# Final norm with loads by pairs of tiles and stores between them; 64-column products in halves of the array

### Which function is being tuned?

```python
# RWKV-7 mixing, 4 heads of 64; the kernel does it in chunks of 128 tokens, per tile t
s = s * w_t - sk[..., None] * (kk_t * a_t) + v_t[..., None] * k_t ;  y_t = s @ r_t
...
x = x + hier_moe(rmsnorm(x, p['norm_ffn']), p)      # top-2 of 16 experts for each token
return rmsnorm(x, norm_final), new

def rmsnorm(x, w):
    y = x32 * lax.rsqrt(jnp.mean(x32 * x32, axis=-1, keepdims=True) + NORM_EPS)
    return (y * w).astype(x.dtype)
```

### What does the change do?

In the prompt stage two groups of products with 64 columns (and the 128-column product that opens their sum) are each written as two products, one for each half of the output rows. In the final norm the wait values are made for five groups of tiles (0-1, 2-3, 4-5, 6-7, 8) and are all read into registers before the first load; stores of tiles 0, 1 and 2 are put between loads; VectorE takes the squares of tiles 0 to 2, with one root for the three; ScalarE takes those of tiles 3 to 8, with a root for each.

```diff
+TILE_GROUPS = 5
...
                 for j in range(2):
-                    o = ps[:, 5, j * P:j * P + P]
-                    pe.matmul(o, KR[t % 2][:, j, 0, :], Z[:, j, :], start=True, stop=False)
+                    for i in (lo, hi):
+                        pe.matmul(ps[i, 5, j * P:j * P + P], KR[t % 2][:, j, 0, i], Z[:, j, :], start=True, stop=False)
                     for x in range(2):
-                        last = pe.matmul(o[:, 64 * x:64 * x + 64], MR[:, 2 * j + x, 0, :], tokV[:, j, 64 * x:64 * x + 64],
-                                         start=False, stop=x == 1)
+                        for i in (lo, hi):
+                            last = pe.matmul(ps[i, 5, j * P + 64 * x:j * P + 64 * x + 64], MR[:, 2 * j + x, 0, i], tokV[:, j, 64 * x:64 * x + 64],
+                                             start=False, stop=x == 1)
...
                 for h in range(H):
-                    last = pe.matmul(ps[:, 5, 256 + h * HC:256 + h * HC + HC], TFC[:, h, :], XC[:, h // 2, 64 * (h % 2):64 * (h % 2) + 64],
-                                     start=True, stop=True)
+                    for i in (lo, hi):
+                        last = pe.matmul(ps[i, 5, 256 + h * HC:256 + h * HC + HC], TFC[:, h, i], XC[:, h // 2, 64 * (h % 2):64 * (h % 2) + 64],
+                                         start=True, stop=True)
...
+        groups = [range(t, min(t + 2, TILES)) for t in range(0, TILES, 2)]
+        own = 3
+        junk_v = zg_flat[:, 3 * D:4 * D]
...
-                for t in range(TILES):
-                    landed = [sp.value_load(route.landed[0:1, t, r:r + 1], min_val=16, max_val=16 * SLOTS // RING) for r in range(RING)]
+                landed = [[sp.value_load(route.landed[0:1, i, r:r + 1], min_val=16, max_val=16 * SLOTS // RING) for r in range(RING)]
+                          for i in range(TILE_GROUPS)]
+
+                def sums_in(i):
                     for r in range(RING):
-                        sp.wait_ge(out_y[r], landed[r])
-                    sp.dma_start(x[t][0:n[t]], sum_rows[t * P:t * P + n[t], :]).then_inc(x_in[t], 16)
-                for t in range(TILES):
+                        sp.wait_ge(out_y[r], landed[i][r])
+                    for t in groups[i]:
+                        sp.dma_start(x[t][0:n[t]], sum_rows[t * P:t * P + n[t], :]).then_inc(x_in[t], 16)
+
+                def rows_back(t):
                     sp.wait_ge(f.y, t + 1)
                     dst = O["y_prompt"][0, t * P:t * P + P, :] if t < NT else O["y_sample"].rearrange("b t d -> (b t) d")
                     sp.dma_start(dst, x[t][0:n[t]]).then_inc(f.out, 16)
+
+                sums_in(0)
+                sums_in(1)
+                rows_back(0)
+                rows_back(1)
+                sums_in(2)
+                sums_in(3)
+                rows_back(2)
+                sums_in(4)
+                for t in range(3, TILES):
+                    rows_back(t)
...
                 act.wait_ge(f.ones, 1)
-                for a, b in pairs_of_tiles:
-                    for t in range(a, b):
-                        act.wait_ge(x_in[t], 16)
-                        act.activation(junk[0:n[t]], x[t][0:n[t]], ACT.Square, accum_out=ssq[0:n[t], 0, t:t + 1])
-                        act.drain()
-                    act.activation(ssq[:, 1, a:b], ssq[:, 0, a:b], ACT.Ln, scale=1.0 / D, bias=NORM_EPS)
+                act.wait_ge(f.sq, own)
+                act.activation(ssq[:, 1, 0:own], ssq[:, 0, 0:own], ACT.Ln, scale=1.0 / D, bias=NORM_EPS)
+                act.drain()
+                act.activation(ssq[:, 0, 0:own], ssq[:, 1, 0:own], ACT.Exp, scale=-0.5).then_inc(f.rstd, 1)
+                for t in range(own, TILES):
+                    act.wait_ge(x_in[t], 16)
+                    act.activation(junk[0:n[t]], x[t][0:n[t]], ACT.Square, accum_out=ssq[0:n[t], 0, t:t + 1])
                     act.drain()
-                    act.activation(ssq[:, 0, a:b], ssq[:, 1, a:b], ACT.Exp, scale=-0.5).then_inc(f.rstd, 1)
+                    act.activation(ssq[:, 1, t:t + 1], ssq[:, 0, t:t + 1], ACT.Ln, scale=1.0 / D, bias=NORM_EPS)
+                    act.drain()
+                    act.activation(ssq[:, 0, t:t + 1], ssq[:, 1, t:t + 1], ACT.Exp, scale=-0.5).then_inc(f.rstd, 1)
...
                 dve.wait_ge(f.w, 16)
+                for t in range(own):
+                    dve.wait_ge(x_in[t], 16)
+                    if t:
+                        dve.wait_ge(f.sq, t)
+                    dve.scalar_tensor_tensor(junk_v, x[t], 1.0, x[t], ALU.mult, ALU.mult, accum_out=ssq[:, 0, t:t + 1]).then_inc(f.sq, 1)
                 for t in range(TILES):
                     dve.wait_ge(x_in[t], 16)
-                    dve.wait_ge(f.rstd, t // 2 + 1)
+                    dve.wait_ge(f.rstd, 1 if t < own else t - own + 2)
```

More of the change, by code:

```diff
@@ L62 @@
 MOE_SEMS = "g0 g1 g2 d0 d1 d2 r0 r1 r2 r3 st ix xg xTp xT gu silu he hT down acc y0 y1 y2 y3".split()
-FIN_SEMS = "w x0 x1 x2 x3 x4 x5 x6 x7 x8 ones rstd y out lastT lastM lastR lastW".split()
+FIN_SEMS = "w x0 x1 x2 x3 x4 x5 x6 x7 x8 ones sq rstd y out lastT lastM lastR lastW".split()
 GATE_PE = {"columns": 1, "transposes": 2, "sums": 3, "rows": 4}
@@ L68 @@
 ROWS_SLOT, SLOTS, RING = 32, 96, 4
-RESIDUAL_AT, ROUTE_SIZE = 2496, 504
+RESIDUAL_AT, ROUTE_SIZE = 2496, 488
+TILE_GROUPS = 5
 SPARE = ROWS_SLOT * RING
@@ L1350, in build @@
                       weight=F.sb("slot_weights", P, TABLE), first=F.sb("first_slot", P, NE + 4, dt=U32),
-                      last=F.sb("last_slot_of_token", P, TILES), landed=F.sb("landed_for_tile", 1, TILES, RING, dt=U32))
+                      last=F.sb("last_slot_of_token", P, TILES), landed=F.sb("landed_for_tiles", 1, TILE_GROUPS, RING, dt=U32))
         h2_rows = nc.dram_tensor("h2_rows", [NTOK + SPARE, D], F32, kind="Internal").ap()
@@ L3045, in experts @@
         last_max = T.sb("last_slot_of_tile", TILES, 1)
-        ring_at, by_ring = T.sb("ring_offsets", 1, TILES, RING), T.sb("landed_sums", 1, TILES, RING)
+        ring_at, by_ring = T.sb("ring_offsets", 1, TILE_GROUPS, RING), T.sb("landed_sums", 1, TILE_GROUPS, RING)
+        last_of = T.sb("last_slot_of_group", 1, TILE_GROUPS)
         x_in = [f[f"x{t}"] for t in range(TILES)]
         ssq = T.sb("final_ssq", P, 2, TILES)
-        pairs_of_tiles = [(t, min(t + 2, TILES)) for t in range(0, TILES, 2)]
+        groups = [range(t, min(t + 2, TILES)) for t in range(0, TILES, 2)]
+        own = 3
+        junk_v = zg_flat[:, 3 * D:4 * D]
         n = [P] * NT + [NS]
@@ L3289, in _ @@
                 dve.wait_ge(f.lastR, 1)
+                dve.tensor_reduce(last_of[:, 0:NT // 2], ps[0:1, 5, 0:NT].rearrange("p (i b) -> p i b", b=2), AX_X, ALU.max)
+                dve.tensor_copy(last_of[:, NT // 2:], ps[0:1, 5, NT:TILES])
                 dve.drain()
-                dve.tensor_tensor(by_ring[:], ring_at[:], bc(ps[0:1, 5, 0:TILES], 2, RING), ALU.add)
+                dve.tensor_tensor(by_ring[:], ring_at[:], bc(last_of[:], 2, RING), ALU.add)
                 dve.drain()
```

### What did one profiled run look like?

One profiled execution on the slowest core, in us unless ns is written; L12 is line 12 of the kernel. 1 busy time (PEld: TensorE's weight loads), 2 busy tenths in 40 slices (PEclk: granted clock), 3 DMA queues, 4 the chain that ended last, 5 costly groups with the idle time before them and its releaser, 6 DMA issues. The chain is left out here.

```text
span 1229.3 us, 31561 instructions
## 1 busy us (share of the span) xinstructions
PE 1163.2 (95%) x12692; PEld 831.5 (68%) x12692; DVE 526.9 (43%) x1254; ACT 336.7 (27%) x785; POOL 567.2 (46%) x821
## 2 busy tenths in 40 slices
PE   7999999999999999999999999689999999999990
PEld 6788878756656677778764545367777777777760
DVE  5466986654394525645523113532222222222223
ACT  5002012352441245565433222201111111111114
POOL 7612221110750248788632021046666666666662
PEclk9999999999999999999999999889999999999995
DMA  7401120234204110000085214499999897998848
GB/s 215 103 1 36 37 69 18 36 101 116 52 19 95 51 19 18 23 14 19 10 250 188 81 69 138 130 358 372 304 374 334 264 373 233 296 378 270 266 94 266
DMA packets 142875, 187.13 MB, mean 152 GB/s; under 512 B 39464, under 2 KB 89247, under 8 KB 142778
## 3 DMA queue, kind: packets, MB, share of 16 engines
q1 hardware_dynamic: 126010, 164.87, 39.8%
q0 software_dynamic: 15936, 20.57, 8.1%
q10 hardware_dynamic: 832, 0.33, 0.1%
HBM read 156.41 MB, written 29.32 MB: 151 GB/s over the span
## 5 line engine op out<-in xcount | busy, mean ns | idle before, releaser
L526 PE MATMUL ps<-hT,w_in 128*128 128x352 f32 (+1 forms) x624 | 192.6, 464 | 1.7 <-ACT cb L816 1.2
L526 PEld LDWEIGHTS ps<-hT,w_in 128*128 128x128 f32 x624 | 116.4, 190 | 66.5 <-issue 4.1
L3131 POOL DMA_INDIRECT sum_rows<-slot_out,scatter_rows x76 | 121.9, 1604 | 38.7 <-POOL scatter_rows L3130 26.1
L3266 DVE TENSOR_TENSOR slot_T<-slot_raw_T,vecs 128x256 f32<-128x256 f32 x75 | 32.4, 432 | 210.3 <-PE ps L3179 210.3
L3179 PE MATMUL ps<-qkv,slot_T 128*32 128x256 f32 x1920 | 109.9, 379 | 3.0 <-DVE slot_T L3266 2.2
L3179 PEld LDWEIGHTS ps<-qkv,slot_T 128*32 128x32 f32 x1920 | 74.9, 110 | 31.7 <-DVE slot_T L3266 3.6
L3108 POOL DMA_INDIRECT gathered<-h_rows,gather_rows x79 | 83.3, 1055 | 19.7 <-issue 12.3
L3223 ACT ACTIVATE slot_silu<-ps 128x128 f32<-128x128 f32 x77 | 21.4, 277 | 225.0 <-PE ps L3179 222.7
L3179 PE MATMUL ps<-cb,slot_T 128*32 128x256 f32 x1408 | 80.6, 379 | 0.0
L3179 PEld LDWEIGHTS ps<-cb,slot_T 128*32 128x32 f32 x1408 | 55.4, 110 | 20.5
L3229 ACT ACTIVATE slot_out<-ps,slot_weights 128x256 f32<-128x256 f32 x76 | 36.1, 474 | 112.2 <-PE ps L3190 112.2
(11 more groups left out here) (776 smaller groups left out, 2375.7 us busy)
## 6 DMA issues: line engine op xcount, KB each, us to landing
qkv<-in_expert_w_gate SPq DMA_DIRECT2D x6, 2048.0 KB
qkv<-in_expert_w_up SPq DMA_DIRECT2D x6, 2048.0 KB
qkv<-in_expert_w_down SPq DMA_DIRECT2D x6, 2048.0 KB
cb<-in_expert_w_gate SPq DMA_DIRECT2D x5, 2048.0 KB
cb<-in_expert_w_up SPq DMA_DIRECT2D x5, 2048.0 KB
zg<-in_expert_w_down SPq DMA_DIRECT2D x5, 2048.0 KB, 21.8
third_w_down<-in_expert_w_down SPq DMA_DIRECT2D x5, 2048.0 KB
w_in<-in_w_in SPq DMA_DIRECT2D x18, 512.0 KB, 5.0
```

Source lines behind the costliest of these rows:

```text
L526: last = pe.matmul(pbank(b)[:, c, 0:n], w[:, k, :], hT[:, k, c * CH:c * CH + n], start=(k == 0), stop=(k == KD - 1))
L3131: pool.indirect_dma_start(quarter_sums, bass.IndirectOffsetOnAxis(ap=sidx[:, r:r + 1], axis=0), y[r][:], None, compute_op=ALU.add).then_in ...
L3266: dve.tensor_tensor(xT[:], xr[:], bc(nf, 2, ROWS_SLOT), ALU.mult).then_inc(s.xT, 1)
```

### What were the times without the change?

| what | value |
|---|---|
| median of 3 runs | 1232.22 us (1229.83 to 1232.34) |
| the profiled execution's own time, its span | 1230.99 us, 1229.3 us |
| TensorE busy (matmul) | 1163.2 us, 95% |
| TensorE busy (weight load) | 831.5 us, 68% |
| VectorE busy | 526.9 us, 43% |
| ScalarE busy | 336.7 us, 27% |
| GpSimd busy | 567.2 us, 46% |
| SyncE's register loads of the wait values (line 3095) | 36, of 268 ns, from 1166.2 to 1215.2 us |
| ScalarE's squares of one tile (line 3247) | 1056 ns |
| VectorE's scaling of one tile (line 3318) | 1282 ns |

### What happened to the run time?

About level: a run takes 0.22% less time than it did.

| kernel | median | runs | range |
|---|---|---|---|
| before | 1232.22 us | 15 | 1229.83 to 1235.54 |
| changed | 1229.66 us | 15 | 1227.62 to 1232.23 |

The ratio is 0.9978, with a 95% interval of 0.9969 to 0.9988: 2.7 us faster (1.5 to 3.8), where 4.3 was forecast. The profiled execution took 1229.27 us, with a span of 1227.5.

The account below looks back on a forecast made before the run. The prediction took TensorE as the limit in the prompt stage and SyncE's queue in the final norm; 1232.2 less 3.3 for the end less 1.0 for the halves gave 1227.9 us, range 1224.5 to 1231.0.

Parts of the forecast that it names:

- The queue of SyncE is the limit in the final norm: Final norm: eight full loads take 21.55 us, one every 2.9 us, with wait values read into registers between them.
- Stores put between loads bring the end forward: Final norm: stores 0 and 1 ahead of the loads of tiles 4 to 7; end at 1225 to 1226, 3.3 us off.
- 410 GB/s from the first store on: Final norm: after store 0, 6.5 MB left take 16 us at 410 GB/s, plus some 2 us of completion.
- the forecast's 1206 to 1208: Final norm: expected time in us of store 0; before, the first store starts only after the ninth load at 1216.26.
- strongest way to slower: SyncE's waits for rows 0 and 1 hold tiles 4-7, ScalarE's squares last, halves 0.02 us more each pair: 1235 us; 0.05.
- VectorE is free and may take three squares: Final norm: VectorE is free from about 1197.5, so store 0 is expected near 1206 to 1208.
- The halves gain 1 us: Prompt stage: the 128 instructions in halves gain 0 to 3 us, likeliest 1, as different column groups could overlap better.
- The price per load: Prompt stage: 64x64 weights cost 0.056 us each; twice that is the present 0.11 us, so by them nothing is won.
- every weight load is followed at once by the next: Prompt stage: TensorE is the limit, almost never idle; weight loads follow without a break, about 0.11 us per instruction.
- The sum: Whole kernel: 1232.2 less 3.3 (final norm) less 1.0 (prompt stage), about 1227.9 us.

### Why was the prediction right, and which of its terms were off?

The forecast was 1227.9 us, the measured median is 1229.66; the direction was right and the size was 4.3 us where 2.6 to 2.7 came.

**Main cause.** Two parts made the kernel faster. In the final norm SyncE no longer reads four wait values into registers ahead of each load of sums; before, these reads took 2.3 of the 2.9 us between two loads, the loads of tiles 4 to 8 left 2.7 to 2.9 us apart, and the stretch from the last expert product to the end went from 29.69 to 26.75 us. In the prompt stage products in halves took 1.86 us off. Both hold over the eight profiles: the end took 29.0 to 30.0 us in the three with the old final norm, 26.5 to 26.9 in the four with the new one, and the last square sums of the prompt stage started at 632.2 to 632.9 us without halves and at 629.95 to 630.95 with them. Together this is 4.8 us in the profiled pair. That pair lost 3.0 us of it between the stages, nearly all at TensorE's granted clock: the hand-over took 15.10 us instead of 12.11, with the fill of identity products at 0.50 for longer (1.2 us) and a second fall to 0.50 in the first expert product (1.7 us). With the gap at the hand-over closed in both kernels, the changed one was 3.9 us faster (2.7 to 5.1).

That the clock is also why the medians are only 2.6 us apart is argued and not shown. The mean granted clock is 0.9787 over the 15 runs of the changed kernel and 0.9791 over the 29 and over the 17 later runs of the kernel before, which is hardly a difference, and the intervals 1.5 to 3.8 and 2.7 to 5.1 overlap.

**The queue of SyncE is the limit in the final norm (right).** The prediction read it from evenly spaced loads, one every 2.9 us. The single distances are 2.7 to 4.2 us, and only from tile 4 on are they even. With reads ahead, one wait for two tiles and nothing else of the norm's new order, the end took 25.75 us and the kernel 1228.81 us.

**Stores put between loads bring the end forward (wrong in the mechanism, near in the sum by luck).** 3.3 us were forecast for the end and 2.9 came. The stores held loads back. With them the load of tile 4 left 6.8 to 6.9 us after the last expert product, 0.18 us behind the store of tile 1, in four profiles; before it left 5.3 us after it, and with all loads ahead of the stores 3.7. That kernel, which also leaves the squares to ScalarE, had an end 1.0 us shorter still. The forecast let the DMA engines run at 410 GB/s from the first store on, 18 us to the end. It took 21.5 us (1205.96 to 1227.5), with 2.2 us at 48 GB/s or less. What made up for it is that the first store left 5.2 us after the last product, where the forecast's 1206 to 1208 meant 6.4 to 8.4. With all loads ahead of the stores, the nine loads were out by 1207.9 and the first store left at 1208.4, because ScalarE took its first square only at 1204.0, after its table load.

**Its strongest way to slower (it happened, in small).** The prediction named waits for the first stores that hold back tiles 4 to 7, and squares of ScalarE that come last. Both are in the trace of the changed kernel: the hole near 1205, and a chain that from 1214.18 on runs over ScalarE's squares and roots, 1.6 to 1.9 us a tile, to the last row scaling at 1222.64. They cost less than the register reads had.

**VectorE is free and may take three squares (half wrong).** It was idle, but beside its squares of two SBUF operands GpSimd's scatter issue took 2.35 us instead of 1.60 and its one-column copy 1.61 instead of 0.61, and the last scatter that belongs to an expert product left 3.38 us after that product instead of 1.80. The loads of tiles 4 to 7 were held by the store ahead of them anyway, so no cost of this is shown.

**The halves gain 1 us (the mechanism was half seen, the size too small).** The price per load was taken from 64x64 weights, 0.056 us. The loads for halves of the columns with all 128 rows cost 0.035 to 0.039 us against 0.11, and a tile got 0.27 us shorter after 0.05 to 0.09 us at each change of width. That is 1.86 us for the stage. The prediction's reading that every weight load is followed at once by the next holds inside a group only: in a tile of 23.36 us the weight loads are busy for 18.46 and the products for 22.57. The halves alone gave a kernel of 1231.7 us, 1.3 below the kernel before beside it.

**No term for the clock (missing).** The sum took the stages in between as unmoved. They are not: between the two marks of the hand-over eight profiles show 12.1, 12.3, 15.0, 15.1 and 15.1 us with the transpose behind the fill, and 11.6, 11.7 and 11.7 with it ahead. The long kind came with the halves alone, with the final norm alone and with both, so no single part of the change is needed for it. The mean granted clock also differs from run to run: of 29 runs of the kernel before, the six at 0.982 or 0.983 took 1228.4 to 1231.5 us and the three at 0.975 or 0.976 1235.3 to 1238.6. The Trainium skill, page TensorE: Matmul & The Clock Gate, Part 1, says that the number of slow products varies from run to run of the same kernel; the spread of the clock in these runs agrees.

**What stays open.** Whether the change makes the long hand-over, or the fall of the clock near 657, more likely than before is not settled. The latter was seen in two of the four profiles with halves and in none of the four without, which is too few to tell. So it also stays open what took some 2 us of the 4.8 from the medians.

### What carries over to other kernels?

Read wait values into registers in time that is idle anyway: four reads took 2.3 us per transfer here, where the transfer's own issue took 0.32, and they look in a profile like spaced DMA issues with no wait recorded. Put no store that still waits for its rows ahead of loads in one queue: here the load of tile 4 left 6.8 to 6.9 us after the last expert product behind two stores, and 3.7 ahead of them. Before moving work to an idle VectorE, look at what GpSimd does at that moment, above all the small copies that feed its scatters. Where TensorE is filled over a gap, put what others wait for ahead of the fill: this one move took 2.8 us off the median of the kernel before, about as much as the whole change. With it the changed kernel was 7.5 and 6.9 us below the kernel before beside it, and without it 2.6.

### What did the runs show of the hardware that was not expected?

- Float32 weight loads of 128 rows and 64 columns, alternating between the halves of the array, cost 0.035 to 0.039 us each in sequence, against 0.11 for 128 columns and 0.056 for 64x64.
- A gap of 2.2 to 2.4 us on TensorE soon after its clock had risen was followed by a fall to 0.50 in three of five profiles. In these three the clock had risen some 0.9 us before the gap, in the two others some 2.2 us before it (estimates from the clock means of 2 us windows). Without the gap there was no fall in three of three.
- Beside VectorE's squares of 1024 columns, a GpSimd copy of one column took 1.61 us instead of 0.61 and the issue of a scatter 2.35 instead of 1.60.
- One kernel's own runs span 10.2 us (1228.4 to 1238.6), the slow ones at the lower mean granted clock (0.975 against 0.983).
